# Expert up biases: loaded into all partitions and added on VectorE, in place of selecting matmuls

**Trace summary.** How to read it: one execution, slowest core, us unless ns; L and a number is a source line. 1 busy time by engine, 2 the same in 40 slices (tenths; PEclk the granted TensorE clock), 3 DMA queues, 4 the chain that set the end, 5 groups by cost and what they waited for, 6 DMA issues and landing times.

```text
span 2431.6 us, 30253 instructions
## 1 busy us (share of the span) xinstructions
PE 2258.0 (93%) x10196; PEld 1809.4 (74%) x10196; DVE 1584.4 (65%) x1757; ACT 1300.4 (53%) x1525; POOL 320.1 (13%) x411
## 2 busy tenths in 40 slices
PE   5888799899899999999788999999999999999995
PEld 4777577666566688888657888888888888888884
DVE  4677534444333434434548889889888988988982
ACT  5444334334222333322227777777777777777772
POOL 1333200200122100000150110110110111011000
PEclk8999799999899999999779999999999999999997
DMA  4110042211111234335469999999999999999983
GB/s 171 52 53 26 1 151 92 103 61 44 35 37 42 96 96 133 133 95 160 174 120 387 372 368 377 379 372 378 367 375 373 371 378 366 387 368 373 380 302 118
DMA packets 89988, 526.75 MB, mean 217 GB/s; under 512 B 13876, under 2 KB 14900, under 8 KB 39128
## 3 DMA queue, kind: packets, MB, share of 16 engines
q1 hardware_dynamic: 80072, 500.76, 55.0%
q0 software_dynamic: 9856, 25.21, 4.7%
HBM read 510.69 MB, written 25.99 MB: 221 GB/s over the span
## 4 chain that ended last, share of the span: by engine, by line
PE 63%; DMA 1%; DVE 1%; issue 0%; POOL 0%; ACT 0%; SPq 0%; DVEq 0%; POOLq 0%
PE bank L1931 14%; PE bank L1929 14%; PE bank L1930 14%; PE bank L1504 4%; PE bank L1505 4%; PE bank L1506 4%; PE bank L1950 1%; PE bank L1964 1%; DMA moe_raw<-in_w_moe 1%; PE bank L1940 1%; PE bank L1541 1%; PE bank L1543 1%; PE bank L1542 1%; PE bank L1621 1%; PE bank L1566 0%; DMA acc<-y_daT 0%
## 5 line engine op out<-in xcount | busy, mean ns | idle before, releaser
L1920 DVE TENSOR_TENSOR moe_lo<-moe_raw,moe_hi 128x2048 fp32r<-128x2048 f32 x380 | 850.2, 2283 | 5.9 <-ACT moe_hi L1913 5.9
L1913 ACT ACTIVATE moe_hi<-moe_raw 128x2048 fp32r<-128x2048 f32 x380 | 728.4, 1919 | 165.9 <-PE bank L1931 147.9
L1929 PE MATMUL bank<-moe_hi,moe_XTh 128*128 128x512 f32 x1024 | 405.2, 396 | 3.3 <-DVE moe_lo L1920 3.3
L1930 PE MATMUL bank<-moe_lo,moe_XTh 128*128 128x512 f32 x1024 | 404.8, 395 | 0.0
L1931 PE MATMUL bank<-moe_hi,moe_XTl 128*128 128x512 f32 x1024 | 404.4, 395 | 0.0
L166 ACT ACTIVATE unit_hi<-unit_raw 128x1024 fp32r<-128x1024 f32 x116 | 122.5, 1059 | 282.3 <-DMA unit_raw<-in_w_units 267.3
L172 DVE TENSOR_TENSOR unit_lo<-unit_raw,unit_hi 128x1024 fp32r<-128x1024 f32 x116 | 141.6, 1225 | 180.9 <-ACT unit_hi L166 178.2
L1929 PEld LDWEIGHTS bank<-moe_hi,moe_XTh 128*128 128x128 f32 x1024 | 194.3, 190 | 44.0 <-DVE moe_lo L1920 3.6
L1931 PEld LDWEIGHTS bank<-moe_hi,moe_XTl 128*128 128x128 f32 x1024 | 193.8, 189 | 44.6
L1930 PEld LDWEIGHTS bank<-moe_lo,moe_XTh 128*128 128x128 f32 x1024 | 193.9, 189 | 44.4
L1929 PE MATMUL bank<-moe_hi,moe_aTh 128*128 128x512 f32 x512 | 200.5, 392 | 2.1 <-DVE moe_aTl L2024 2.1
(11 more groups left out here) (347 smaller groups left out, 3705.4 us busy)
## 6 DMA issues: line engine op xcount, KB each, us to landing
moe_raw<-in_w_moe SPq DMA_DIRECT2D x384, 1024.0 KB, 7.1
unit_raw<-in_w_units SPq DMA_DIRECT2D x116, 512.0 KB, 3.5
da_slab<-in_w_qkv SPq DMA_DIRECT2D x8, 1536.0 KB, 6.6
x_sb<-in_x SPq DMA_DIRECT2D x4, 512.0 KB, 5.2
yda_d<-y_daT SPq DMA_DIRECT2D x1, 2048.0 KB, 7.0
y_daT<-in_blocks_qk SPq DMA_DIRECT2D x1, 2048.0 KB, 7.8
y_daT<-yda_d SPq DMA_DIRECT2D x1, 2048.0 KB, 8.2
y_daT<-in_x SPq DMA_DIRECT2D x1, 2048.0 KB, 9.7
```

The costliest lines, as they stand in the source:

```text
L1913: nc.scalar.activation(HI[pos % 6][:], RAW[pos][:], ACT.Copy).then_inc(s_hi, 1)
L1920: nc.vector.tensor_tensor(LO[pos][:], RAW[pos][:], HI[pos % 6][:].bitcast(F32), ALU.subtract).then_inc(s_lo, 1)
L1929: nc.tensor.matmul(bank[:], xh[:, x], HI[ring][:, w], start=start and k == 0, stop=False)
L1930: nc.tensor.matmul(bank[:], xh[:, x], LO[pos][:, w], start=False, stop=False)
```

**Timings so far.**

- median of 3 runs: 2433.47 us (2432.25 to 2435.36)
- the profiled execution: 2433.2 us, its span 2431.6 us
- busy: TensorE, VectorE, ScalarE, GpSimd: 93%, 65%, 53%, 13% of the span
- granted TensorE clock, mean: 0.957
- moved by DMA: 526.75 MB
- loads of expert weight units: 384 of 1024 KB, 7.1 us from issue to landing (median)

**Task.**

```python
def moe_ffn(xn, router_w, router_b, w_gate_up, b_gate_up, w_down, b_down):
    ...
    top_v, top_i = lax.top_k(logits, TOP_K)          # 4 of 32 experts
    ...
    h = lax.ragged_dot(xs, w_gate_up, group_sizes) + b_gate_up[e_sorted]
    gate, up = h[:, :D_FF], h[:, D_FF:]              # D_FF = 1024
    gate = jnp.minimum(gate, SWIGLU_LIMIT)
    up = jnp.clip(up, -SWIGLU_LIMIT, SWIGLU_LIMIT)
    a = (up + 1.0) * (gate * jax.nn.sigmoid(SWIGLU_ALPHA * gate))
    y = lax.ragged_dot(a, w_down, group_sizes) + b_down[e_sorted]
    ...
```

**Patch.** The four selecting products per expert, `moe_sel` and the all-expert `moe_bias` in two parts go, with their preparation in the routing stage. Instead the expert's bias row of 2048 f32 is loaded from DRAM into all 128 partitions, into one of two buffers, on the queue that loads the weights. VectorE adds the gate part to the gate bank and writes it to SBUF (`moe_sg`), from where ScalarE takes Silu in place; and it adds 1.0 and the up part to the up bank into `moe_um` and then clamps that in place. The order of the sums is thus another: the bias is added after the products. The load of the next expert's row is issued between the weight loads, at unit position 4.

```diff
-            for dst, name in ((braw[0:NE, :], "b_gu"), (braw[NE:2 * NE, :], "b_gu"), (gf[:], "g_ffn"), (rw[:], "rw"),
+            for dst, name in ((gf[:], "g_ffn"), (rw[:], "rw"),
                               (rbias[:], "rb"), (rev[:], "rev"), (eb[:], "eb"), (tri[:], "tri"), (iota[:], "iota"),
                               (tokf[:], "tokf"), (pad[:], "pad"), (lim[:], "lim"), (bdn[:], "b_dn"), (K.rec[:], "rec"),
-                              (K.orec[:], "orec"), (K.moe_pick[:], "pick")):
+                              (K.orec[:], "orec")):
                 sp.dma_start(dst, A[name]).then_inc(s_c, 16)
             for u in range(4):
                 sp.dma_start(K.moe_raw[u][:], A["w_moe"][u]).then_inc(K.s_moew[u], 16)
             sp.dma_start(K.lists.rearrange("(p r) f -> p (r f)", p=P), A["fill"]).then_inc(K.s_fill, 16)
             sp.dma_start(K.over, A["ove"]).then_inc(K.s_fill, 16)
+            sp.wait_ge(s_add, START + 2 * KT)
+            sp.dma_start(K.moe_bias[0][:], A["b_gu"][0:1, :].broadcast_to([P, 2 * FF])).then_inc(K.s_bias[0], 16)
...
-            act.wait_ge(s_b1, 1)
-            nc.scalar.activation(K.moe_bias[0:64, :], braw[:], ACT.Copy).then_inc(s_bh, 1)
...
-            chain(nc.gpsimd.memset(K.moe_bias[64:P, :].bitcast(F32), 0.0))
...
-            for j in (1, 3):
-                op = nc.vector.tensor_scalar(braw[:, j * 512:(j + 1) * 512], braw[:, j * 512:(j + 1) * 512], 1.0, None, ALU.add)
-            op.then_inc(s_b1, 1)
...
-            dve.wait_ge(s_bh, 1)
-            nc.vector.tensor_tensor(K.moe_bias[NE:2 * NE, :], braw[NE:2 * NE, :], K.moe_bias[NE:2 * NE, :].bitcast(F32),
-                                    ALU.subtract)
...
         if j == 0:
             pe.wait_ge(s_XTl, n + 1)
-            pe.wait_ge(s_sel, n + 1)
         if j % 2 == 0 and not (isinstance(n, int) and n == 0):
             pe.wait_ge(s_a, n * 2 + (j // 2 - 1))
-        nc.tensor.matmul(Hb[j][:], sel[par][:], K.moe_bias[:, j * HF:(j + 1) * HF], start=True, stop=False)
         for half in range(2):
             done, pos, ring = places[half]
-            unit(pe, done, pos, ring, Hb[j], XTh[par], XTl[par], 4 * half, False, half == 1)
+            unit(pe, done, pos, ring, Hb[j], XTh[par], XTl[par], 4 * half, half == 0, half == 1)
...
-    def silu(act, n, half, ready):
-
-        act.wait_ge(s_use, ready)
-        if not (isinstance(n, int) and n == 0 and half == 0):
-            act.wait_ge(s_a, n * 2 + half)
-        nc.scalar.activation(sg[:], Hb[2 * half][:], ACT.Silu, scale=ALPHA).then_inc(s_sg, 1)
-
-    def swiglu(dve, n, half, ready):
-
+    def load_bias(sp, e, par):
+
+        sp.dma_start(bias[par][:], A["b_gu"][ds(e, 1)].broadcast_to([P, 2 * FF])).then_inc(s_bias[par], 16)
+
+    def add_gate(dve, n, par, half, ready, loaded):
+
+        dve.wait_ge(s_bias[par], loaded)
         dve.wait_ge(s_use, ready)
         if not (isinstance(n, int) and n == 0 and half == 0):
             dve.wait_ge(s_a, n * 2 + half)
-        nc.vector.tensor_scalar(um[:], Hb[2 * half + 1][:], 1.0 - LIMIT, 1.0 + LIMIT, ALU.max,
-                                ALU.min).then_inc(s_cl, 1)
+        nc.vector.tensor_tensor(sg[:], Hb[2 * half][:], bias[par][:, 2 * half * HF:(2 * half + 1) * HF],
+                                ALU.add).then_inc(s_ga, 1)
+
+    def silu(act, n, half):
+
+        act.wait_ge(s_ga, n * 2 + (half + 1))
+        nc.scalar.activation(sg[:], sg[:], ACT.Silu, scale=ALPHA).then_inc(s_sg, 1)
+
+    def swiglu(dve, n, par, half, ready):
+
+        dve.wait_ge(s_use, ready)
+        if not (isinstance(n, int) and n == 0 and half == 0):
+            dve.wait_ge(s_a, n * 2 + half)
+        nc.vector.scalar_tensor_tensor(um[:], Hb[2 * half + 1][:], 1.0, bias[par][:, (2 * half + 1) * HF:(2 * half + 2) * HF],
+                                       ALU.add, ALU.add).then_inc(s_up, 1)
+        dve.wait_ge(s_up, n * 2 + (half + 1))
+        nc.vector.tensor_scalar(um[:], um[:], 1.0 - LIMIT, 1.0 + LIMIT, ALU.max, ALU.min).then_inc(s_cl, 1)
         dve.wait_ge(s_cl, n * 2 + (half + 1))
         dve.wait_ge(s_sg, n * 2 + (half + 1))
...
-    def bias_row(pool, n, par, e, free):
-
-        if free is not None:
-            hold(K, pool, s_use, free)
-        nc.gpsimd.tensor_copy(sel[par][:], K.moe_pick[:, ds(e, 1)].broadcast_to([P, P])).then_inc(s_sel, 1)
...
-            def refill(n, first=False):
+            def refill(n, par, first=False):
 
                 for pos in range(12):
                     if first and pos in DOWN:
                         continue
+                    if first and pos == 2:
+                        sp.wait_ge(K.s_acc, 32)
+                        load_bias(sp, 1, 1)
+                    elif pos == 4:
+                        sp.wait_ge(s_a, n * 2)
+                        load_bias(sp, n + 1, 1 - par)
                     sp.wait_ge(s_use, count(n, pos))
                     load(sp, n if pos in DOWN else n + 1, pos)
 
-            refill(0, True)
-            with sp.Fori(1, NE - 1) as n:
-                refill(n)
+            refill(0, 0, True)
+            with sp.Fori(0, NE // 2 - 1) as pair:
+                refill(pair * 2 + 1, 1)
+                refill(pair * 2 + 2, 0)
...
-                        silu(act, n, 0, count(n, 1))
+                        silu(act, n, 0)
...
+            def turn(n, par, more, loaded, first=False):
                 for slot in range(12):
                     if slot == 0 and not first:
-                        swiglu(dve, n - 1, 1, n * 12)
-                    if slot == 2 and not first:
-                        keep_a_lo(dve, n - 1, 1)
+                        swiglu(dve, n - 1, 1 - par, 1, n * 12)
+                    if slot == 2:
+                        add_gate(dve, n, par, 0, count(n, 1), loaded)
+                        if not first:
+                            keep_a_lo(dve, n - 1, 1)
                     if slot == 4:
-                        swiglu(dve, n, 0, count(n, 3))
+                        swiglu(dve, n, par, 0, count(n, 3))
...
                     if slot == 10:
+                        add_gate(dve, n, par, 1, count(n, 9), loaded)
...
-            K.moe_bias, K.moe_pick = K.place("moe_bias", 2 * FF, K.base[K.mix_tmp.name], R32), K.sb("moe_pick", [P, NE], ctx=c0)
+            K.moe_bias = [K.place("moe_bias0", 2 * FF, K.base[K.mix_tmp.name]),
+                          K.place("moe_bias1", 2 * FF, K.base[K.y_daT.name] + 4 * 2 * KT * P)]
+            K.s_bias = [nc.alloc_semaphore(f"moe_bias{i}") for i in range(2)]
```

More of the change, by code:

```diff
@@ L1418, in stage_mix @@
     G = rt("spots", 0, 16 * P)[:].rearrange("p (k t r) -> p k t r", k=TOPK, t=TT)
-    braw = rt("braw", 2048, 2 * FF, parts=64)
     R = rt("told", 2048, 16 * 3 * NE)[:].rearrange("p (k t f e) -> p k t f e", k=TOPK, t=TT, f=3)
@@ L1434, in stage_mix @@
     (s_wx, s_xhi, s_xlo, s_c, s_ss, s_rs, s_hn, s_hd, s_tr, s_trk, s_lg, s_ind, s_pos, s_ex, s_exd, s_rw, s_oh, s_li,
-     s_first, s_nb, s_off, s_cb, s_cbT, s_cbTk, s_bd, s_h1, s_b1, s_bh, s_mhi, s_mlo) = (K.sem("rt_" + n) for n in (
+     s_first, s_nb, s_off, s_cb, s_cbT, s_cbTk, s_bd, s_h1, s_mhi, s_mlo) = (K.sem("rt_" + n) for n in (
          "out_units", "out_units_hi", "out_units_lo", "const", "sumsq", "rstd", "hn", "hn_stored", "hnT", "hnT_kept",
          "logits", "chosen", "places", "shifted", "exp", "told", "spots", "listed", "first", "blocks", "offsets",
-         "shares", "sharesT", "sharesT_kept", "bias_down", "h1", "bias_up", "bias_hi", "moe_hi", "moe_lo"))
-    CONSTS = 16 * 16
+         "shares", "sharesT", "sharesT_kept", "bias_down", "h1", "moe_hi", "moe_lo"))
+    CONSTS = 13 * 16
     b_k = lambda a: a.unsqueeze(1).broadcast_to([P, TOPK, TT, NE])
@@ L1869, in stage_moe @@
     Xg, LG = K.moe_Xg, K.moe_LG
-    sel = [K.rounded(f"moe_sel{i}", K.y_daT, P, (2 * KT + i) * P) for i in range(2)]
+    bias, s_bias = K.moe_bias, K.s_bias
     LS, LO_list = (sb(n, [P, 4], I32) for n in ("LS", "LO"))
     Hb, Yb, Tb = K.banks[0:4], K.banks[4:6], K.banks[6:8]
-    (s_hi, s_lo, s_use, s_LS, s_XT, s_XTh, s_XTl, s_sel, s_sg, s_cl, s_a, s_aT, s_aTh, s_aTl,
+    (s_hi, s_lo, s_use, s_LS, s_XT, s_XTh, s_XTl, s_ga, s_sg, s_up, s_cl, s_a, s_aT, s_aTh, s_aTl,
      s_ys, s_sc, s_LO) = (K.sem("moe_" + n) for n in (
-         "unit_hi", "unit_lo", "unit_used", "list_late", "XT", "XT_hi", "XT_lo", "bias_row",
-         "silu", "up_clipped", "a", "aT", "aT_hi", "aT_lo", "y", "scattered", "over_list"))
+         "unit_hi", "unit_lo", "unit_used", "list_late", "XT", "XT_hi", "XT_lo", "gate_added",
+         "silu", "up_added", "up_clipped", "a", "aT", "aT_hi", "aT_lo", "y", "scattered", "over_list"))
     CAPPED = ALPHA * LIMIT / (1.0 + math.exp(-ALPHA * LIMIT))
@@ L2092, in item @@
                 sp.wait_ge(s_use, i * 12 + B)
+                sp.wait_ge(s_a, n * 2)
+                load_bias(sp, e, 0)
                 for pos in ORDER:
@@ L2160, in turn @@
                     if slot == 10:
```

(28 more changed lines are left out.)

**Predicted.** The prediction took the transfers to become the bound in place of TensorE, likeliest at 36.1 us per expert: 0.5 us more each, 15 us over 31 turns. It forecast 2448 us, range 2403 to 2490, slower at 0.55.

**Effect.** New time over old: 1.0101, so slower.

| | before | after |
|---|---|---|
| median | 2434.41 us (4 runs) | 2460.66 us (4 runs, 2456.51 to 2468.5) |
| ratio, 95% interval | | 1.0101 [1.0076, 1.0127] |
| profiled execution, its span | 2433.2, 2431.6 us | 2468.5, 2466.9 us |
| one expert turn in the steady stretch | 35.75 us | 36.64 us |

The kernel became about 1.0% slower. The turn is read from GpSimd's copy of the next expert's list (`moe_LG`), one in each turn: before from 1311.68 to 2312.77 us over 28 turns, after from 1356.41 to 2345.62 us over 27. A turn is one expert, and the 0.88 us more per turn (before rounding) make 27.4 us over 31 turns, about the measured difference of the medians (26.3 us). The profiled execution after is the slowest of its four.

A forecast was written before the change was run, and what follows sets the result against it.

The forecast's parts named there:

- The four products hold TensorE: Expert stage, TensorE: removing four selecting products frees at most 0.24 us each, 0.95 us per expert, leaving 34.6 us.
- The added passes: Expert stage, VectorE: four 128x512 passes at 0.69 us add 2.8 us per expert to 31.4, needing 34.2 us.
- the coupling: Expert stage: ScalarE's silu now also waits for VectorE, with 12 subtractions in the same queue; no size given.
- The bound moves to the transfers: Expert stage, DMA queues: 1.05 MB bias row beside 12.6 MB weights makes 35.7 to 38.2 us per expert, likeliest 36.1.
- The strongest way to the other side: Expert stage: longer load queue lets transfers run faster than shown, TensorE stays the bound, 2405 us; faster overall had 0.33.
- The routing stage loses a few microseconds: Routing stage: a few microseconds of bias preparation go and one load is added.

**Why the time went up, and where the prediction was right by luck.**

The main cause of the slower kernel is VectorE's queue in the expert stage. A turn, the time from one expert to the next, took 35.75 us before and 36.64 us after; after, 33.7 us of VectorE's work and 2.9 us of its waits for ScalarE fill it. The four selecting products that went had cost 0.92 us a turn on TensorE. With the bias loads taken out and all the added work kept, the kernel took 2458.2 us, the same as the full change (2460.7 us) within the spread, and the same 36.64 us a turn. With the additions, and with them ScalarE's wait for VectorE, taken out and the loads kept, it took 2439.5 us.

The kernel has three bounds close to each other, and each was reached in a run ("roundings" are ScalarE's roundings of the activations to fp32r):

| kernel | bound | turn | median |
|---|---|---|---|
| before | TensorE, 148 products | 35.75 us | 2434.4 us |
| products gone, no loads, no additions | TensorE, 144 products | 34.83 us | 2406.1 us |
| loads, no additions | transfers, after nine turns or so | 36.3 us | 2439.5 us |
| additions, no loads | VectorE with its waits | 36.64 us | 2458.2 us |
| the full change | VectorE with its waits | 36.64 us | 2460.7 us |
| the full change, roundings ahead of Silu | transfers, after nine turns or so | 36.2 us | 2434.2 us |
| the same without the loads | TensorE | 34.83 us | 2401.2 us |

Point by point:

- *The four products hold TensorE for at most 0.95 us per expert.* Right: 35.75 less 34.83 is 0.92 us, and the time without them and without their replacement was 28 us lower.
- *The added passes bring VectorE to 34.2 us, just under the 34.6 us of TensorE, so it fits.* This is the step that failed. The work was even less than forecast, 33.7 us, as the clamp fell from 687 to 427 ns when its input moved to SBUF. But VectorE takes its work in order, and its waits count where they hang on VectorE itself. The change made ScalarE's Silu wait for VectorE's gate addition, and at both places where that happens the next thing VectorE wants is a rounding that stands behind Silu in ScalarE's order. That is addition, Silu, rounding, subtraction in strict sequence, 1.67 and 1.19 us of idle VectorE per turn. Before the change VectorE waited longer at the same places, about 3.8 us a turn (55.5 and 50.8 us in 28 turns), and this cost nothing: Silu then waited for TensorE, which was busy throughout and set the turn. Putting the roundings ahead of Silu, and changing nothing else, took the kernel from 2460.7 to 2434.2 us. This is more than the 0.4 us a turn between this bound and the next, as seven turns ran at 34.8 us before the transfers took hold. The prediction named the coupling in one sentence, as a wait of ScalarE, and gave it no price.
- *The bound moves to the transfers, 35.7 to 38.2 us a turn, likeliest 36.1.* The size was right, the place was not. The transfers with the bias row do need 36.2 to 36.3 us, shown in the two kernels in which nothing slower stood in the way. In the changed kernel they are hidden behind VectorE's 36.64 us: no load is waited for after the start of the stage, and a unit lands, counted from its issue, in 8.4 us where it lands in over 21 us in the kernels that the transfers bound. The time came out 13 us above the forecast: 0.5 us more per turn was forecast and 0.88 us measured, which makes 12 us over 31 turns.
- *The strongest way to the other side: a lead of about 21 us lets the loads run on, TensorE stays the bound, 2405 us.* The lead is real but it is spent once. In the kernels bound by transfers the first turns took 34.8 us while the landing grew, from 12.6 us at 1300 to 1350 us to over 22 us; then the turn went to 36.2 or 36.3 us.
- *The routing stage loses a few microseconds.* Not shown. GpSimd's first copy of a list began at 1211.9 us before, and between 1210.2 and 1219.7 us in six profiled executions of kernels with the new routing stage.

The forecast of slower, and the time within the range, thus rested on a bound that lies 0.4 us a turn below the true one. That the two lie so close is luck, and so is part of the size: the 36.1 us was picked between 35.7 and 38.2 us and not worked out.

The Trainium skill, "VectorE: DVE Perf Modes", § Why PSUM operands drop a tier, says that an fp32 operation with a PSUM operand stays at the slowest rate. Its § Mode 2×_2P says that an operation with one tensor input in SBUF can use both read ports for it. The trace agrees: 687 ns for the clamp on a bank in PSUM, 427 ns in SBUF.

The Trainium skill, "Perfetto Trace Analysis", § Identifying the Most-Contended Engine, takes the most-contended engine as the one to improve first; it goes by occupancy for VectorE, by the HBM bandwidth in use for DMA, and not by the busy share for TensorE. For VectorE the measurement here decides otherwise: busy for 92% of the time from 1300 to 2300 us it bound the kernel, and busy for 96% it did not bind the one in which its waits had been cleared and the loads taken out. The transfers' engines showed 101% and TensorE 97% in the first.

What stays open: the start of the stage, where a unit is waited for (34.6 us in the chain of waits after, 27.1 us before, in one profiled execution each), was not isolated. From GpSimd's first copy of a list to its fourth it took 99.8 us before, 105.2 us after, and 96.8 to 103.0 us in the other five kernels.

**What to carry to other kernels.**

When work moves to an engine with room, price its turn as work plus those waits that the new hand-overs make hang on that engine itself, and look at what the partner engine does between receiving and giving back. The order of two instructions, at two places, was worth 26 us here, as much as the whole change cost. A wait that hangs on another engine, which sets the turn, is only slack, however long. When the bounds lie within some 5% of each other (34.8, 36.2 and 36.6 us a turn here), costs do not add: find each by taking away the others. A late bound on transfers shows by the time to landing growing toward the buffers' lead, not by the share of busy DMA engines, which was 99% to 102% from 1300 to 2300 us in every one of these kernels.

**What the runs showed of the hardware that was not expected.**

The same copy of four numbers per partition on GpSimd (`moe_LG`) took 186 ns before and 1559 ns on average after. Before, from GpSimd's timeline:

```profile
1776.34 0.19 POOL L2039 COPY moe_LG<-first 128x4 int32 x1 [4.13 <-PE bank L1940]
...
1812.22 0.19 POOL L2039 COPY moe_LG<-first 128x4 int32 x1 [4.27 <-PE bank L1940]
```

After, from the same view:

```profile
1796.01 1.68 POOL L2042 COPY moe_LG<-first 128x4 int32 x1 [1.89 <-PE bank L1932]
```

It ends at 1797.69 us. The subtraction on VectorE beside it, from the chain of waits of the kernel after (start, duration), ends at 1797.63 us:

```profile
1795.35 2.28 DVE moe_lo L1912
```

The copy did not end until the subtraction had. Before the change the copy fell into a gap: VectorE was idle from 1775.41 to 1777.32 us, waiting for ScalarE, around the copy at 1776.34 us. The Trainium skill, "SBUF — State Buffer", § SBUF: two separate sides, describes this as a lock on the port pair that VectorE and GpSimd share, held for a whole instruction, when VectorE has two inputs in SBUF and GpSimd reads SBUF; this case fits it from GpSimd's side. On VectorE nothing is seen of it, 2283 ns for a subtraction before and 2284 ns after. It doesn't set the turn: in the full change with ScalarE's roundings ahead of Silu and without the loads, GpSimd's other copy of the kind (`moe_LS`) took 1482 ns on average, and TensorE was still full, at 34.83 us a turn.

The bias row of 8 KB that is written to 128 partitions took about as long as a weight unit of as many bytes: 9.0 us from issue to landing against 8.4 us, 23.1 against 21.1 us in the kernel with the loads and without the additions, which the transfers bound. There the queues moved 395 GB/s from 1800 to 2000 us, weights, bias rows and indirect transfers together.
